# The last feed-forward's up-projection with low and high activation rows in one matmul record

## The chip, the cores and the metric

The kernel runs on one core of one Trainium2 chip. The metric is the device time of one execution in microseconds (us). Three executions of the kernel before took 1815.92, 1816.70 and 1816.97 us; their median, 1816.7 us, is the time before.

## What is computed

Two layers of a trunk over 256 latent tokens (`x`) and 256 context tokens (`xc`), width 1024, float32. Each layer is a half-step feed-forward, two token mixers (windowed attention and a short gated convolution) merged into one projection, and a second half-step feed-forward. All sub-layers are shifted, scaled and gated by a conditioning vector. The reference, cut to what matters here:

```
D_MODEL, D_FF, SEQ, CTX_LEN, DEPTH = 1024, 2816, 256, 256, 2

def swiglu(h, wi, wo):
    a, g = jnp.split(h @ wi, 2, axis=-1)       # value a, gate g
    return (jax.nn.silu(g) * a) @ wo

# in trunk_layer, the second feed-forward of a layer:
x = x + 0.5 * mod[:, 8] * swiglu(modulate(rmsnorm(x, norm_w[2]), mod[:, 6], mod[:, 7]), ffn2_wi, ffn2_wo)
if not last:
    ...                                         # the same for the context tokens xc

return rmsnorm(x, final_norm_w)                 # after both layers
```

The last feed-forward (second of layer 1) runs over the 256 latent tokens alone. The change touches its first product only, `h @ ffn2_wi[1]`, 1024 by 5632.

## The kernel before, in words

Every float32 product is made of three float32r products. A weight tile is split into a high part `wH` (rounded to float32r by ScalarE) and a low part `wL` (the remainder, by VectorE), an activation into `hH` and `hL`, and the result is wH x hH + wH x hL + wL x hH, summed in PSUM. `triple` (lines 590 to 596) writes these three matmuls: line 594 is wH x hH, line 595 is wH x hL, line 596 is wL x hH.

Weights stream from HBM in pieces of 128 x 1024 float32 (512 KB) through a ring of four slots: SyncE loads `raw`, ScalarE's `hi` (line 1086) writes `wH`, VectorE's `lo` (line 1391) writes `wL`, TensorE multiplies. Semaphores count pieces: `hi_done`, `lo_done`, and `w_used` when TensorE has finished one. `hi` of a piece waits until the piece four before it is used.

In a feed-forward (`ffn`, `ffn_act`, `ffn_dve`; f = 3 is the last one, v = 5 its normalised input, t = 256 tokens), the first product is made in 11 groups of two 128-row tiles of value and gate. A group is four pieces: j = 0 value, channels 0 to 511 of the width; j = 1 gate, the same channels; j = 2 value, channels 512 to 1023; j = 3 gate. The value goes to PSUM banks 0 and 1, the gate to banks 2 and 3. A piece is 4 chunks of channels x 2 tiles x 3 matmuls = 24 matmuls of 256 columns (`columns_piece`). The first group is written by `opening`, which follows the normalisation chunk by chunk and interleaves the pieces j = 2 and j = 3. The ten other groups are TensorE's loop (`group`).

Each group is evacuated while TensorE is in the next one. ScalarE copies the value banks to `T[:, 0:2]` (`value_evac`, line 1206, semaphore `a_out`) and puts the gate banks through Silu into `T[:, 2:4]` (`silu_evac`, line 1187, semaphore `g_silu`). VectorE multiplies (`product`, line 1615), ScalarE rounds the product to `GH` (line 1194), VectorE writes the remainder `GL` (line 1623). TensorE's waits that bear on this are in `group`: `a_out` of the group before ahead of piece j = 0, and `g_silu` of the group before ahead of piece j = 1.

ScalarE's order in a group is: hi of piece j = 2, hi of piece j = 3, Silu and rounding of the group before, hi of the next two pieces, value copies. VectorE's is: lo of j = 2, lo of j = 3, product and remainder of the group before, lo of the next two pieces. Both orders are written out by hand and each engine keeps its order.

After the last group, TensorE goes straight into the second product (`rows_piece`, pieces of `ffn2_wo`, results in eight banks, operands `GH` and `GL`). Its first two pieces are already converted; its third, on ScalarE's queue, stands behind the last Silu, the last rounding and `root_table`, a one-element square root (line 1095) that brings the table for the final normalisation.

The place of an activation row in SBUF is chosen by `LEAD` (16 columns, 64 bytes) and `SHORT_AT` (112 columns, 448 bytes). Counted from the start of the region that `h_lead`, `nearH` and `hN` share, a 512-column row of `hH` begins at 64 bytes past a multiple of 2048, a 256-column row at 64 + 448 = 512 bytes past one, and a row of `nearH` (used by layer 1's mixers) at a multiple of 2048. `GH` begins 64 bytes past a multiple of 512; its 256-column halves (columns 0 and 256) therefore do too.

## Time and profile before

| | |
|---|---|
| median of three executions | 1816.7 us |
| the profiled execution, its own time | 1811.83 us |
| its span, first to last instruction | 1809.7 us |
| TensorE matmul busy | 1791.7 us (99%) |
| VectorE busy | 1155.0 us (64%) |
| ScalarE busy | 704.8 us (39%) |
| granted TensorE clock | 1.000 |
| groups 2 to 11 of the last first product | 1631.2 to 1740.9 us of the span |

The profile shows one execution. Busy time of an engine counts its instructions; matmuls are pipelined, so that each record lasts longer (0.28 us for 256 columns) than the distance to the next start, and the pace of TensorE is read from starts. A row of the timeline has the start in us from the span's start, the duration in us, engine, line, operation, output<-inputs with shapes, and the count when equal instructions were merged; brackets hold the idle time before it and what ended it. PE is TensorE, ACT ScalarE, DVE VectorE, PEld TensorE's weight load.

### The profile page before, as it was taken

Reading aid. Unit: us, or ns where it says so; the run is one execution under the profiler, and the core shown is the slowest. Engines: PE = TensorE matmul, PEld = TensorE weight load, DVE = VectorE, ACT = ScalarE, POOL = GpSimd, SP = SyncE. Lnnn points to the kernel's source line nnn. Section 1 sums busy time; section 2 is a strip of 40 time slices with the busy share of each in tenths; the row PEclk is TensorE's granted clock in tenths of the full one; section 3 lists DMA queues with packets and bytes.
Section 4 is the critical chain, followed back from the end, with each engine's and each line's share of the span. In section 5 each row is a group of like instructions: output and inputs, shape, how many; then the busy total and the mean of one; then the engine's idle time right before and its main releaser. Section 6 shows DMA issues by size and latency. Waiting matters only on the chain.

```text
span 1809.7 us, 26047 instructions
## 1 busy us (share of the span) xinstructions
PE 1791.7 (99%) x9993; PEld 1541.8 (85%) x9993; DVE 1155.0 (64%) x1503; ACT 704.8 (39%) x1111; POOL 99.8 (6%) x174
## 2 busy tenths in 40 slices
PE   9999999999999999999999999999999999999998
PEld 6888888898888889888888898888888889999998
DVE  5888737656564266888738668888322587676554
ACT  3433332146344324433332144333321475556553
POOL 0110001010000001000001010100000100000000
PEclk9999999999999999999999999999999999999999
DMA  9766427423222223666427436664232245546653
GB/s 336 239 196 195 143 93 253 130 71 107 79 71 82 86 85 132 192 195 194 143 90 256 131 119 191 191 195 149 94 105 93 71 145 143 149 148 208 193 192 115
DMA packets 187892, 271.48 MB, mean 150 GB/s; under 512 B 25388, under 2 KB 154908, under 8 KB 187804
## 3 DMA queue, kind: packets, MB, share of 16 engines
q1 hardware_dynamic: 168912, 202.74, 36.6%
q0 software_dynamic: 18432, 67.12, 12.1%
q8 instruction: 63, 1.03, 0.2%
q10 hardware_dynamic: 460, 0.39, 0.1%
q14 instruction: 25, 0.20, 0.0%
HBM read 269.16 MB, written 1.05 MB: 149 GB/s over the span
## 4 chain that ended last, share of the span: by engine, by line
PE 92%; DVE 4%; ACT 1%; SPq 1%; issue 1%; DMA 1%; DVEq 0%; ACTq 0%
PE ps L594 23%; PE ps L595 23%; PE ps L596 23%; PE scored L594 3%; PE scored L596 2%; PE scored L595 2%; PE turned L594 2%; PE turned L595 2%; PE turned L596 2%; PE ps L655 2%; PE ps L669 2%; PE ps L659 2%; DVE wL L1391 1%; PE turned L968 1%; SPq L437 1%; PE scored L937 1%
## 5 line engine op out<-in xcount | busy, mean ns | idle before, releaser
L1391 DVE TENSOR_TENSOR wL<-raw,wH 128x1024 fp32r<-128x1024 f32 x362 | 441.2, 1223 | 453.1 <-ACT wH L1086 452.4
L1086 ACT ACTIVATE wH<-raw 128x1024 fp32r<-128x1024 f32 x364 | 383.1, 1057 | 660.1 <-PE ps L596 647.4
L594 PE MATMUL ps<-hH,wH 128*128 128x512 f32 (+1 forms) x1592 | 580.1, 364 | 0.6 <-ACT T L1187 0.6
L595 PE MATMUL ps<-hL,wH 128*128 128x512 f32 (+1 forms) x1592 | 578.1, 363 | 0.0
L596 PE MATMUL ps<-hH,wL 128*128 128x512 f32 (+1 forms) x1592 | 578.0, 363 | 0.0
L594 PEld LDWEIGHTS ps<-hH,wH 128*128 128x128 f32 x1592 | 298.9, 188 | 51.8 <-issue 3.6
L596 PEld LDWEIGHTS ps<-hH,wL 128*128 128x128 f32 x1592 | 298.9, 188 | 48.3
L595 PEld LDWEIGHTS ps<-hL,wH 128*128 128x128 f32 x1592 | 298.9, 188 | 47.0
L594 PE MATMUL ps<-GH,wH 128*128 (+2 forms) x376 | 131.5, 350 | 0.0
L596 PE MATMUL ps<-GH,wL 128*128 (+2 forms) x376 | 131.2, 349 | 0.0
L595 PE MATMUL ps<-GL,wH 128*128 (+2 forms) x376 | 131.2, 349 | 0.0
L1442 DVE SCALAR_TENSOR_TENSOR acc<-adaC,cact,acc 128x1024 f32<-128x1024 f32 x96 | 118.8, 1279 | 0.0
L1206 ACT ACTIVATE T<-ps 128x512 f32<-128x512 f32 (+1 forms) x88 | 43.1, 542 | 154.3 <-PE ps L596 149.2
L1194 ACT ACTIVATE GH<-T 128x512 f32 (+3 forms) x88 | 49.4, 580 | 96.7 <-DVE T L1615 96.7
L594 PEld LDWEIGHTS ps<-GH,wH 128*128 128x128 f32 x376 | 70.8, 188 | 9.4
L596 PEld LDWEIGHTS ps<-GH,wL 128*128 128x128 f32 x376 | 70.7, 188 | 9.4
L595 PEld LDWEIGHTS ps<-GL,wH 128*128 128x128 f32 x376 | 70.8, 188 | 9.3
L569 POOL TENSOR_TENSOR T<-T 128x256 f32<-128x256 f32 x30 | 23.0, 767 | 966.3 <-ACT T L1091 965.4
L1615 DVE TENSOR_TENSOR T<-T 128x512 f32<-128x512 f32 (+1 forms) x88 | 50.8, 618 | 31.2 <-ACT T L1187 31.2
L1442 DVE SCALAR_TENSOR_TENSOR acc<-adaW,cact,acc 128x1024 f32<-128x1024 f32 x56 | 69.3, 1277 | 0.0
L594 PE MATMUL ps<-nearH,wH 128*128 128x256 f32 x240 | 68.2, 284 | 0.0
L655 PE MATMUL ps<-hH,wH 128*128 128x256 f32 (+1 forms) x208 | 64.6, 330 | 2.9 <-ACT hH L1110 2.1
(247 smaller groups left out, 2523.7 us busy)
## 6 DMA issues: line engine op xcount, KB each, us to landing
raw<-in_ffn_wi SPq DMA_DIRECT2D x176, 512.0 KB, 3.7
raw<-in_ffn_wo SPq DMA_DIRECT2D x88, 512.0 KB, 3.5
raw<-in_w_in SPq DMA_DIRECT2D x60, 512.0 KB, 3.9
adaC<-in_w_ada POOLq DMA_DIRECT2D x48, 512.0 KB, 4.6
adaW<-in_w_ada POOLq DMA_DIRECT2D x32, 512.0 KB, 4.6
adaA<-in_w_ada POOLq DMA_DIRECT2D x24, 512.0 KB, 4.4
adaB<-in_w_ada POOLq DMA_DIRECT2D x24, 512.0 KB, 4.7
raw<-in_w_out SPq DMA_DIRECT2D x16, 512.0 KB, 3.4
```

Source lines behind the costliest of these rows:

```text
L594: mm(dst, wa, ra, start=start, stop=False, **kw)
L595: mm(dst, wa, rb, start=False, stop=False, **kw)
L596: return mm(dst, wb, ra, start=False, stop=stop, **kw)
L655: mm(ps[banks(j) + b][:, cols], wH[:, s, w], h_of(v)[0][:, kk, rows], start=(kk == 0 and cols.start == 0), stop=False, skip_group_check=True)
L659: mm(ps[banks(j) + b][:, cols], wL[:, s, w], h_of(v)[0][:, kk, rows], start=False, stop=False, skip_group_check=True)
L669: last = mm(ps[banks(j) + b][:, cols], wH[:, s, weights(j, kk % 4, b)], h_of(v)[1][:, kk, rows], start=False, stop=(kk == DC - 1), skip_gr ...
L1086: av(wH[:, s, :], raw[:, s, :], ACT.Copy).then_inc(hi_done, 1)
L1194: av(dst, T[:, 2 + b, 0:t], ACT.Copy).then_inc(g_hi, 1)
L1206: av(T[:, b, 0:t], ps[b][:, 0:t], ACT.Copy).then_inc(a_out, 1)
L1391: tt(wL[:, s, :], raw[:, s, :], wH[:, s, :].bitcast(F32), ALU.subtract).then_inc(lo_done, 1)
L1442: stt(dst[:, v, :], src, cact[:, v, k:k + 1], dst[:, v, :], ALU.mult, ALU.add).then_inc(acc_step, 1)
L1615: tt(T[:, 2 + b, 0:t], T[:, 2 + b, 0:t], T[:, b, 0:t], ALU.mult).then_inc(g_prod, 1)
```

## The change

Only v = 5, the input of the last feed-forward, is concerned. Its high and low rows go into one tensor `hN` in the place of `nearH` and `nearL`: `hPair[:, 0]` holds the low rows, `hPair[:, 1]` the high rows. Counted from the region's start, a low row begins 64 bytes past a multiple of 2048, and a high row, 4080 columns or 16320 bytes further, at a multiple of 2048.

In the ten looped groups, `pair_piece` takes the place of `columns_piece`. wH meets low and high row in one matmul of 512 columns, whose result fills a bank: low part in columns 0 to 255, high part in columns 256 to 511. wL x high row is a matmul of 256 columns on the bank's upper half. A piece is 8 + 8 = 16 matmuls instead of 24. The first group (`opening`) keeps its matmuls but writes its parts to the same two halves.

The two halves are added afterwards. ScalarE copies the lower half to the idle upper columns of `T` (`value_evac`, `gate_low`), and VectorE adds PSUM's upper half to it (`value_sum`, `gate_sum`). `a_out` is now counted by VectorE's add, and Silu reads the sum in `T` instead of PSUM. TensorE's waits are unchanged. The diff, cut to its core:

```diff
@@ -166,6 +166,9 @@
+        with ExitStack() as r:
+            r.enter_context(nc.sbuf_tensor("pair_lead", [P, LEAD], F32))
+            hN = r.enter_context(nc.sbuf_tensor("hN", [P, 2, DC * TOK - LEAD], F32R))
...
+        hPair = hN[:, :, 0:(2 * DC - 1) * SEQ].rearrange("p s (k t) -> p s k t", t=SEQ)
...
+        a_low, g_low, g_sum = sem("a_low"), sem("g_low"), sem("g_sum")
...
+        def h_row(v, part, m, hf):
+            if v == 5:
+                return hPair[:, 1 - part, 2 * m]
+            return h_of(v)[part][:, m, h_span(v, hf)]
...
@@ opening(), chunk() @@
+                    apart = v == 5
+                    hcols = slice(SEQ, TOK) if apart else cols
+                    hrow = hPair[:, 1, 2 * kk] if apart else h_of(v)[0][:, kk, rows]
+                    lrow = hPair[:, 0, 2 * kk] if apart else h_of(v)[1][:, kk, rows]
-                            mm(ps[banks(j) + b][:, cols], wH[:, s, w], h_of(v)[0][:, kk, rows], start=(kk == 0 and cols.start == 0), stop=False,
+                            mm(ps[banks(j) + b][:, hcols], wH[:, s, w], hrow, start=(kk == 0 and cols.start == 0), stop=False,
...
-                            last = mm(ps[banks(j) + b][:, cols], wH[:, s, weights(j, kk % 4, b)], h_of(v)[1][:, kk, rows],
+                            last = mm(ps[banks(j) + b][:, cols], wH[:, s, weights(j, kk % 4, b)], lrow,
...
+            def pair_piece(n0, j, banks, kh, i):
+                s = (n0 + j) % RING
+                pe.wait_ge(lo_done, i * 4 + (n0 + j + 1))
+                for k in range(4):
+                    kk = 4 * kh + k
+                    for b in range(2):
+                        w = slice(k * 2 * P + b * P, k * 2 * P + (b + 1) * P)
+                        both = ps[banks + b].rearrange("p (s t) -> p s t", s=2)
+                        mm(both, wH[:, s, w], hPair[:, :, 2 * kk], start=(kk == 0), stop=False, skip_group_check=True)
+                        last = mm(both[:, 1], wL[:, s, w], hPair[:, 1, 2 * kk], start=False, stop=(kk == DC - 1),
+                                  skip_group_check=True)
+                last.then_inc(w_used, 1)
...
@@ ffn(), group() @@
-                        columns_piece(n0, j, 2 * (j % 2), j // 2, t, i, span(t))
+                        if f == 3:
+                            pair_piece(n0, j, 2 * (j % 2), j // 2, i)
+                        else:
+                            columns_piece(n0, j, 2 * (j % 2), j // 2, t, i, slice(0, t))
...
@@ ScalarE @@
+            def gate_low(i):
+                for b in range(2):
+                    act.wait_ge(w_used, i * RING + (FIRST["wi2", 1] + 4))
+                    wait(act, g_sum, i * 2)
+                    av(T[:, 2 + b, SEQ:TOK], ps[2 + b][:, 0:SEQ], ACT.Copy).then_inc(g_low, 1)
...
             def silu_evac(f, t, i):
                 for b in range(2):
+                    if f == 3:
+                        act.wait_ge(g_sum, i * 2 + (b + 1))
+                        av(T[:, 2 + b, 0:t], T[:, 2 + b, 0:t], ACT.Silu).then_inc(g_silu, 1)
+                        continue
...
-                        av(T[:, b, 0:t], ps[b][:, 0:t], ACT.Copy).then_inc(a_out, 1)
+                        if f == 3:
+                            av(T[:, b, SEQ:TOK], ps[b][:, 0:SEQ], ACT.Copy).then_inc(a_low, 1)
+                        else:
+                            av(T[:, b, 0:t], ps[b][:, 0:t], ACT.Copy).then_inc(a_out, 1)
...
                 def group(i):
                     hi(n0, 2, i)
+                    if f == 3:
+                        gate_low(i - 1)
                     hi(n0, 3, i)
                     silu_evac(f, t, i - 1)
...
                 value_evac(i)
+                if f == 3:
+                    gate_low(i)
                 silu_evac(f, t, i)
...
@@ VectorE @@
+            def value_sum(n0, i):
+                for b in range(2):
+                    dve.wait_ge(a_low, i * 2 + (b + 1))
+                    dve.wait_ge(g_prod, i * 2 + 2 * GROUPS * 3)
+                    tt(T[:, b, 0:SEQ], ps[b][:, SEQ:TOK], T[:, b, SEQ:TOK], ALU.add).then_inc(a_out, 1)
+
+            def gate_sum(n0, i):
+                for b in range(2):
+                    dve.wait_ge(g_low, i * 2 + (b + 1))
+                    dve.wait_ge(g_lo, i * 2 + 2 * GROUPS * 3)
+                    tt(T[:, 2 + b, 0:SEQ], ps[2 + b][:, SEQ:TOK], T[:, 2 + b, SEQ:TOK], ALU.add).then_inc(g_sum, 1)
...
                 def group(i, j=None):
                     lo(n0, 2, i)
                     tile(j)
+                    if f == 3:
+                        gate_sum(n0, i - 1)
                     lo(n0, 3, i)
...
                     lo(n0, 5, i)
                     tile(None if j is None else j + 3)
+                    if f == 3:
+                        value_sum(n0, i)
...
                 lo(n0 + 4 * i + 5)
+                if f == 3:
+                    value_sum(n0, i)
+                    gate_sum(n0, i)
                 product(f, t, i)
```

How the instructions stand. First TensorE, at the start of a looped group's piece j = 1, before (`hH`, `hL` are high and low rows):

```order
L708 REGISTER_ALU [waits g_silu]
L594 MATMUL ps<-hH,wH 128x256 [waits lo_done]
L595 MATMUL ps<-hL,wH 128x256
L596 MATMUL ps<-hH,wL 128x256
L594 MATMUL ps<-hH,wH 128x256
```

and in the changed kernel (`hN` holds both; line 741 is the pair, line 742 is wL x high row):

```order
L735 REGISTER_ALU [waits g_silu]
L741 MATMUL ps<-hN,wH 128x512 [waits lo_done]
L742 MATMUL ps<-hN,wL 128x256
L741 MATMUL ps<-hN,wH 128x512
L742 MATMUL ps<-hN,wL 128x256
```

Three matmuls have become two over the same 768 columns; the wait ahead of the piece stays. Next ScalarE after the opening, before (line 1086 is `hi`, 1206 the value copy, 1187 Silu):

```order
L1206 ACTIVATE T<-ps 128x256 [waits w_used] x2
L1086 ACTIVATE wH<-raw 128x1024 [waits w_used,loaded0]
L1086 ACTIVATE wH<-raw 128x1024 [waits w_used,loaded1]
L1187 ACT_TABLE_LOAD [waits g_lo]
L1187 ACTIVATE T<-ps 128x256 [waits w_used]
L1187 ACTIVATE T<-ps 128x256 [waits g_lo,w_used]
```

and in the changed kernel (line 1118 is `hi`, 1250 the value's lower half, 1218 `gate_low`, 1226 Silu, 1237 the rounding):

```order
L1250 ACTIVATE T<-ps 128x256 [waits w_used] x2
L1118 ACTIVATE wH<-raw 128x1024 [waits w_used,loaded0]
L1218 ACTIVATE T<-ps 128x256 [waits w_used] x2
L1118 ACTIVATE wH<-raw 128x1024 [waits w_used,loaded1]
L1226 ACT_TABLE_LOAD
L1226 ACTIVATE T<-T 128x256 [waits g_sum] x2
L1237 ACTIVATE GH<-T 128x256 [waits g_prod] x2
```

Two gate copies stand between the two conversions, and Silu waits for VectorE's sum; the table load ahead of it waits for nothing. Last the end of the first product, VectorE and ScalarE of the changed kernel (line 1443 is `lo`, 1682 `value_sum`, 1689 `gate_sum`, 1667 the product; 1127 `root_table`):

```order
L1443 TENSOR_TENSOR wL<-raw,wH 128x1024 [waits hi_done] x2
L1682 TENSOR_TENSOR T<-ps,T 128x256 [waits g_prod,a_low] x2
L1689 TENSOR_TENSOR T<-ps,T 128x256 [waits g_lo,g_low] x2
L1667 TENSOR_TENSOR T<-T 128x256 [waits a_out,g_silu] x2
L1675 TENSOR_TENSOR GL<-T,GH 128x256 [waits g_hi] x2
```

```order
L1218 ACTIVATE T<-ps 128x256 [waits g_sum,w_used] x2
L1226 ACTIVATE T<-T 128x256 [waits g_sum] x2
L1237 ACTIVATE GH<-T 128x256 [waits g_prod] x2
L1127 ACT_TABLE_LOAD
L1127 ACTIVATE root<-epsT 128x1
```

Before, the same place of ScalarE was:

```order
L1206 ACTIVATE T<-ps 128x256 [waits w_used] x2
L1187 ACTIVATE T<-ps 128x256 [waits g_lo,w_used] x2
L1194 ACTIVATE GH<-T 128x256 [waits g_prod] x2
L1095 ACT_TABLE_LOAD
L1095 ACTIVATE root<-epsT 128x1
```

A copy on ScalarE and an add on VectorE have come between the last gate matmul and Silu, ahead of everything that follows on ScalarE.

## Rows read from the trace of the kernel before

**Rows 1.** The page: busy times, and the chain that ended last.
```profile
PE 1791.7 (99%) x9993; PEld 1541.8 (85%) x9993; DVE 1155.0 (64%) x1503; ACT 704.8 (39%) x1111; POOL 99.8 (6%) x174
...
PE 92%; DVE 4%; ACT 1%; SPq 1%; issue 1%; DMA 1%; DVEq 0%; ACTq 0%
```

**Rows 2.** Timeline of TensorE, first and last record of four unbroken stretches.
```profile
380.20 0.28 PE L595 MATMUL scored<-GL,wH 128*128 128x256 f32 x1
...
387.88 0.28 PE L596 MATMUL ps<-GH,wL 128*128 128x256 f32 x1
...
1312.60 0.39 PE L594 MATMUL scored<-GH,wH 128*128 128x512 f32 x1
...
1334.14 0.39 PE L596 MATMUL ps<-GH,wL 128*128 128x512 f32 x1
...
1450.90 0.39 PE L655 MATMUL ps<-nearH,wH 128*128 128x512 f32 x1
...
1453.23 0.63 PE L669 MATMUL ps<-nearL,wH 128*128 128x512 f32 x2
...
1645.60 0.28 PE L596 MATMUL ps<-hH,wL 128*128 128x256 f32 x1
...
1740.80 0.28 PE L596 MATMUL ps<-hH,wL 128*128 128x256 f32 x1
```

**Rows 3.** Timeline after the opening: VectorE, ScalarE, TensorE.
```profile
1618.09 0.87 DVE L1468 SCALAR_TENSOR_TENSOR T<-X,normA,scored 128x256 f32<-128x256 f32 x2 [0.64 <-PE scored L843]
...
1628.88 2.36 DVE L1391 TENSOR_TENSOR wL<-raw,wH 128x1024 fp32r<-128x1024 f32 x2 [0.47 <-ACT wH L1086]
...
1630.05 0.66 ACT L1206 ACTIVATE T<-ps 128x256 f32<-128x256 f32 x2 [0.26 <-PE ps L669]
1630.60 2.01 ACT L1086 ACTIVATE wH<-raw 128x1024 fp32r<-128x1024 f32 x2
1632.63 1.28 ACT L1187 ACT_TABLE_LOAD   x1
1633.92 0.66 ACT L1187 ACTIVATE T<-ps 128x256 f32<-128x256 f32 x2
...
1631.21 0.28 PE L594 MATMUL ps<-hH,wH 128*128 128x256 f32 x1
...
1634.71 0.38 PE L594 MATMUL ps<-hH,wH 128*128 128x256 f32 x1 [0.62 <-ACT T L1187]
```

**Rows 4.** Timeline of a looped group: ScalarE, VectorE, TensorE.
```profile
1643.19 1.06 ACT L1086 ACTIVATE wH<-raw 128x1024 fp32r<-128x1024 f32 x1 [1.11 <-PE ps L596]
1644.16 0.64 ACT L1187 ACTIVATE T<-ps 128x256 f32<-128x256 f32 x2
1645.99 0.77 ACT L1194 ACTIVATE GH<-T 128x256 f32 x2 [1.19 <-DVE T L1615]
...
1645.71 0.28 PE L594 MATMUL ps<-hH,wH 128*128 128x256 f32 x1
```

**Rows 5.** Timeline at the end of the first product: ScalarE, VectorE, TensorE.
```profile
1741.11 0.66 ACT L1187 ACTIVATE T<-ps 128x256 f32<-128x256 f32 x2 [2.06 <-PE ps L596]
1741.99 0.75 ACT L1194 ACTIVATE GH<-T 128x256 fp32r<-128x256 f32 x2 [0.21 <-DVE T L1615]
1742.76 1.28 ACT L1095 ACT_TABLE_LOAD   x1
...
1744.16 3.89 ACT L1086 ACTIVATE wH<-raw 128x1024 fp32r<-128x1024 f32 x4
...
1741.53 0.76 DVE L1615 TENSOR_TENSOR T<-T 128x256 f32<-128x256 f32 x2 [3.48 <-ACT T L1187]
...
1745.24 4.63 DVE L1391 TENSOR_TENSOR wL<-raw,wH 128x1024 fp32r<-128x1024 f32 x4 [2.04 <-ACT wH L1086]
...
1746.24 0.28 PE L596 MATMUL ps<-GH,wL 128*128 128x256 f32 x1
...
1746.52 0.39 PE L594 MATMUL scored<-GH,wH 128*128 128x256 f32 x1
```

14 lines of the change are left out of this document (10 added, 4 removed).

## The prediction, made before the changed kernel was run

> **What bounds the kernel now.** I read the page first: TensorE is busy 99% of the span, and the chain that ended last runs 92% through it [rows 1]. So a microsecond taken from TensorE's pace is gained in full, and every microsecond that TensorE waits is lost in full; work on ScalarE and VectorE costs something only where TensorE waits for its end. Hence two questions: does the new form of the matmuls change TensorE's pace, and do the copies and adds reach TensorE's waits?
>
> For the pace I read the timeline of TensorE, from start to start over unbroken stretches [rows 2]. In the stage of the change, from 1645.60 to 1740.80 us, stand 35 pieces of 24 matmuls, 840 records of 256 columns: 95.20 / 840 = 113.3 ns each, with no wait anywhere. Records of 512 columns on `GH`, 95 of them from 1312.60 to 1334.14, take 226.7 ns: exactly twice as much. The other two stretches show that the pace depends on where the moving rows begin. 64 records of 256 columns on `GH`'s halves, which begin 64 bytes past a multiple of 512, take (387.88 - 380.20) / 64 = 120.0 ns. Ten records of 512 columns on `nearH`, at multiples of 512, take (1453.23 - 1450.90) / 10 = 233 ns. The step between fast and slow is 6.7 ns in both widths, with opposite preferences: the 256-column records are quick at a multiple of 512, the 512-column ones at 64 bytes past it.
>
> For the waits I read the timeline of all engines at the three places where TensorE meets the evacuation: after the opening [rows 3], in a looped group [rows 4], and at the change to the second product [rows 5].
>
> **TensorE's own work.** The ten looped groups have 40 pieces of 8 (chunk, tile) combinations: 320 times, three records of 256 columns become one of 512 and one of 256. By the rows: 3 x 113.3 = 340.0 ns before, 226.7 + 113.3 = 340.0 ns after. The gain of having a third fewer records and weight loads is 0.0 us, since the rows show a cost per column and none per record. It is bounded from both sides by the step of 6.7 ns. Below: if the step is paid once per record, a pair has two instead of three and takes 333.3 ns, 320 x -6.7 ns = -2.1 us. Above: the 512-column record is a mixture that no row shows. Its low half begins at the place that is bad for 256 columns and good for 512, its high half at a multiple of 512. If it costs 233 ns, the change costs +2.1 us; if the wL record is slowed as well (120.0 ns), +4.3 us. I take 0.0, because the low row comes first, and both widths on record with that beginning show the same 2 x 6.7 ns above the columns' own time at the granted 2.4 GHz: 120.0 - 106.7 and 226.7 - 213.3.
>
> The Trainium skill ("TensorE: Matmul & The Clock Gate", section "Back-to-back issue gap") gives a full-speed record N / 2.4 ns plus a fixed 2.5 ns, whatever its width. By that rule 24 records of 256 columns would take 2.62 us, and the 16 new ones 0.02 us less, an estimate of -0.8 us over 40 pieces. The rows do not bear it out: the excess over N / 2.4 is 6.7 ns at 256 columns and 13.3 ns at 512, so it is not fixed. The measured rows decide, and the sum does without it.
>
> In the opening, 32 low-row records of 256 columns move from a multiple of 512 to 64 bytes past one: 0 to 32 x 6.7 ns = 0.2 us, taken as 0.1 us.
>
> **The start of the loop.** Before, ScalarE copied the value at 1630.05, converted two pieces (2.01 us), loaded Silu's table (1.28 us) and did Silu at 1633.92 in 0.66 us; TensorE, held by `g_silu`, went on at 1634.71, 0.13 us after Silu's end [rows 3]. Two things are added.
> - The value. TensorE's loop opened at 1631.21, half a microsecond after the copies' end. Now VectorE must add too, but its queue is busy with two conversions until 1628.88 + 2.36 = 1631.24. Two adds of 256 columns take 0.76 us by the product's pair [rows 5], or 0.87 us by the pair with a PSUM operand at 1618.09 [rows 3]. They end at 1632.0 to 1632.1, so the loop opens 0.9 us late, and its first piece ends 0.9 us late, at about 1634.8.
> - The gate. Two copies now stand between the two conversions. Back-to-back copies start 0.66 - 0.38 = 0.28 us apart, so the second conversion, the table load and Silu come 0.56 us later. Silu's sum is ready by then: VectorE's next conversion ends at about 1633.2, both sums at 1634.0, and the table load waits for nothing. Silu then ends at 1634.58 + 0.56 = 1635.14, or 0.1 us later if reading SBUF makes the pair 0.77 us as in the rounding pair [rows 4]. TensorE goes on at 1635.3 instead of 1634.7.
>
> The two overlap, because the late first piece fills the time in which TensorE would have waited for Silu: +0.6 us in all.
>
> **The nine looped boundaries.** In a group the gate's last matmul releases ScalarE at 1643.19; conversion, Silu at 1644.16, Silu's end at 1644.80. TensorE comes to the piece that needs `g_silu` at 1645.71 [rows 4] and, by the lag above, wants Silu to have ended by 1645.58. Now two copies precede the conversion: +0.56 us, Silu ends at 1645.36, or at 1645.49 with the SBUF pair's 0.77 us. The wait counts are computed in registers inside the loop, which may hold the first copy for another 0.1 us. So 0.2 us of cover at best and none at worst. I put 0 to 0.15 us on each of nine boundaries (0 to 1.4 us) and take 0.05 us, 0.4 us in all. The value has more cover: ScalarE's copies begin one whole piece (24 x 0.1133 = 2.72 us) before TensorE wants the bank, and copies and adds need about 1.3 us. What is queued behind the new instructions, conversions of pieces two or more ahead moves by about 0.6 us; those pieces were converted more than a piece before their use.
>
> **The end.** After the last gate matmul ScalarE went Silu 1741.11, rounding 1741.99, table 1742.76, conversions from 1744.16, and VectorE's remainder of the second product's third piece at 1745.24 took until 1746.47. TensorE started its last matmul before that piece at 1746.24 and should have gone on 0.11 us later, but started at 1746.52 [rows 5]. So this chain already ends last, and nothing covers more. Ahead of it now come a copy and an add. From the first instruction on ScalarE to VectorE's took 1741.53 - 1741.11 = 0.42 us, from VectorE's to ScalarE's next 1741.99 - 1741.53 = 0.46 us; Silu starts 0.88 us later, and everything behind it too. With a PSUM operand (0.48 us instead of 0.42) it is 0.94. +0.9 us, in full. After it TensorE is bound by its own pace again, so nothing gives it back.
>
> **Sum.** 0.0 + 0.1 + 0.6 + 0.4 + 0.9 = +2.0 us. The profiled execution took 1811.83 us (span 1809.7) and would take 1813.8. It lies 4.9 us below the median, and the same difference on the median of 1816.7 gives 1818.7 us.
>
> **Rivals.**
> - The mixed record is slow. The two runs of rows, or the low row's place, cost the pair one or two steps: +2.1 or +4.3 us more, 1820.8 to 1823.0 us, slower than before by over 0.2%. For it: `nearH` at 233 and `GH`'s halves at 120.0 ns, and that no row shows a record with a jump in its middle. Against it: the equal excess of both widths at the low row's beginning. It decides from 1.6 us, that is from 5 ns a pair.
> - The step is paid per record, so that a third fewer records help. -2.1 us against the +2.0 of the waits: 1816.6 us, no change. For it: 113.3 is one step above 106.7. Against it: 226.7 is two steps above 213.3.
> - ScalarE misses TensorE in every group, because copies, register steps and the sum's way through VectorE are longer than worked out: 0.3 to 0.5 us on nine boundaries instead of 0.05, +2.3 to +4.1 us, 1821.0 to 1822.8 us. Against it: each term is a measured pair. It decides from 0.23 us a boundary.
> - The kernel gets faster by over 0.2%. That needs a pair to fall by 17 ns, to 323 ns for 768 columns, of which 320 are the columns' time at 2.4 GHz. The weight loads would have to be what sets the pace at 256 columns, and the 512-column records deny that: at twice the columns and the same load they cost exactly twice.
>
> **Numbers.** Forecast 0.55; slow record 0.22; step per record 0.14; a miss in every group 0.07; faster 0.02. A difference of 0.2% is 3.6 us, about what a measurement of this kernel can tell from no change. Forecast and step per record are within it (0.69), the two slow rivals nearly wholly beyond (0.28 of 0.29), which makes 0.70 and 0.28, and 0.02 is faster. The range goes from the step per record with small waits, 1816.0 us, to the slow record between one and two steps up, 1822.5 us.
>
> **What would show it.** In the changed profile: 16 records a piece with starts 2.72 us from piece to piece (340 ns a pair; 333 or 347 and above speak for a rival). One wait of TensorE at the loop's opening of about 0.9 us, and a shorter one than 0.6 us at the piece behind it. No wait, or waits below 0.15 us, at the nine others. A wait of about 1.1 us instead of 0.17 at the third piece of the second product. Two pairs of copies at 0.66 us and two pairs of adds at 0.76 to 0.87 us in each group. The prediction would be wrong if a pair is off by more than 5 ns, or if TensorE waits for Silu or the value sum by more than 0.25 us in the loop.

## The result, and the profile after

The changed kernel takes 1817.95 us (median of 22 executions, 1815.41 to 1819.95); the kernel before, run beside it, takes 1815.85 us (22 executions, 1811.88 to 1818.53). The measured ratio is 1.0019, with a 95% interval of 1.0013 to 1.0025: 2.4 to 4.5 us slower, about the 0.2% that was called no change. The two medians alone stand 2.1 us apart (1.0012), outside that interval: the times of both kernels fall into groups a few us apart (more on this below), so that one figure for the difference depends on how they are weighed. The forecast was 1818.7 us.

The profiled execution took 1815.58 us (span 1813.5), 3.8 us more than the profiled one of before. The page after has, for [rows 1]:

```profile
PE 1795.6 (99%) x9673; PEld 1532.3 (84%) x9673; DVE 1171.4 (65%) x1547; ACT 711.7 (39%) x1133; POOL 99.5 (5%) x174
...
PE 91%; DVE 4%; ACT 2%; SPq 1%; issue 1%; DMA 1%; DVEq 0%; ACTq 0%
```

TensorE has 320 records fewer (9993 to 9673) and yet is busy 3.9 us longer. VectorE has 44 instructions more, ScalarE 22. What decides is TensorE's pace, which its timeline shows between two pairs of the loop (columns as before; a pair is a 512-column record and the 256-column one behind it):

```profile
1648.84 0.39 PE L741 MATMUL ps<-hN,wH 128*128 128x512 f32 x1
1649.07 0.28 PE L742 MATMUL ps<-hN,wL 128*128 128x256 f32 x1
1649.19 0.40 PE L741 MATMUL ps<-hN,wH 128*128 128x512 f32 x1
...
1738.98 0.39 PE L741 MATMUL ps<-hN,wH 128*128 128x512 f32 x1
```

From 1648.84 to 1738.98 are 260 pairs: 90.14 / 260 = 346.7 ns a pair, where three records of [rows 2] made 340.0. A piece takes 2.773 us instead of 2.720. No wait interrupts these pieces, and the next view says that the clock is not the reason. It is the busy time in the window from 1631 to 1741 us, after and before (columns: window, length; busy us and instructions of TensorE, weight loads, VectorE, ScalarE, GpSimd; granted clock, DMA share, GB/s):

```profile
1631.00:1741.00 110.00, 109.14 (x630) 95.89 (x629) 78.62 (x121) 66.45 (x119) 0.00 (x0) 1.00 0.63 192
```

```profile
1631.00:1741.00 110.00, 109.38 (x965) 109.19 (x964) 63.74 (x81) 60.96 (x101) 0.00 (x0) 1.00 0.65 200
```

The granted clock is 1.00 (2.4 GHz) in both, and DMA is as busy. TensorE issues 630 records instead of 965 in the same time, which is some 315 pairs of 768 columns against 322 threes.

The start of the loop, answering to [rows 3]; timeline of ScalarE, VectorE and TensorE:

```profile
1630.29 0.66 ACT L1250 ACTIVATE T<-ps 128x256 f32<-128x256 f32 x2 [0.34 <-PE ps L684]
...
1631.26 0.40 PE L684 MATMUL ps<-hN,wH 128*128 128x256 f32 x2
1631.31 0.75 DVE L1682 TENSOR_TENSOR T<-ps,T 128x256 f32<-128x256 f32 x2
1631.78 0.66 ACT L1218 ACTIVATE T<-ps 128x256 f32<-128x256 f32 x2
...
1632.19 0.49 PE L741 MATMUL ps<-hN,wH 128*128 128x512 f32 x1 [0.54 <-DVE T L1682]
...
1633.40 1.28 ACT L1226 ACT_TABLE_LOAD   x1
...
1634.70 0.72 ACT L1226 ACTIVATE T<-T 128x256 f32<-128x256 f32 x2
...
1635.55 0.50 PE L741 MATMUL ps<-hN,wH 128*128 128x512 f32 x1 [0.32 <-ACT T L1226]
```

The value sum ends at 1632.06 and TensorE opens the loop 0.13 us later; the two matmuls merged in the row at 1631.26 start 0.11 us apart, so 0.7 us is lost here. Silu ends at 1635.42 and TensorE goes on at 1635.55, after a shorter wait than before (0.32 us instead of 0.62 in the brackets).

A looped group, answering to [rows 4]:

```profile
1643.87 0.28 PE L742 MATMUL ps<-hN,wL 128*128 128x256 f32 x1
...
1644.27 0.66 ACT L1218 ACTIVATE T<-ps 128x256 f32<-128x256 f32 x2 [1.25 <-PE ps L742]
...
1644.78 0.76 DVE L1689 TENSOR_TENSOR T<-ps,T 128x256 f32<-128x256 f32 x2 [0.50 <-ACT T L1218]
1644.82 1.06 ACT L1118 ACTIVATE wH<-raw 128x1024 fp32r<-128x1024 f32 x1
...
1645.77 0.72 ACT L1226 ACTIVATE T<-T 128x256 f32<-128x256 f32 x2
...
1646.65 0.28 PE L742 MATMUL ps<-hN,wL 128*128 128x256 f32 x1
1646.76 0.39 PE L741 MATMUL ps<-hN,wH 128*128 128x512 f32 x1
```

The record at 1643.87 ends the gate. The first copy starts 0.12 us after it has ended, where copies outside the loop start 0.04 us after (the 0.1 us that the prediction allowed for the registers). Conversion and Silu follow; Silu ends at 1646.49, and TensorE would be held until 1646.62 by the lag of 0.13 us. It wants the result at 1646.76, so 0.14 us of cover is left and nothing is lost.

The end of the first product, answering to [rows 5]:

```profile
1744.03 0.66 ACT L1218 ACTIVATE T<-ps 128x256 f32<-128x256 f32 x2 [2.11 <-PE ps L742]
1744.91 0.75 ACT L1226 ACTIVATE T<-T 128x256 f32<-128x256 f32 x2 [0.22 <-DVE T L1689]
1745.82 0.75 ACT L1237 ACTIVATE GH<-T 128x256 fp32r<-128x256 f32 x2 [0.16 <-DVE T L1667]
1746.59 1.28 ACT L1127 ACT_TABLE_LOAD   x1
...
1747.99 3.89 ACT L1118 ACTIVATE wH<-raw 128x1024 fp32r<-128x1024 f32 x4
...
1749.07 3.50 DVE L1443 TENSOR_TENSOR wL<-raw,wH 128x1024 fp32r<-128x1024 f32 x3 [2.04 <-ACT wH L1118]
...
1749.37 0.28 PE L607 MATMUL ps<-GH,wL 128*128 128x256 f32 x1
1750.35 0.38 PE L605 MATMUL scored<-GH,wH 128*128 128x256 f32 x1 [0.70 <-DVE wL L1443]
```

Silu starts 1744.91 - 1744.03 = 0.88 us later than the copy that took its place, the whole chain behind it is late by that, and TensorE stands from 1749.37 to 1750.35, 0.98 us from start to start, against 0.28 before. The wait itself is 0.87 us instead of 0.17, less than the 1.1 us that the prediction named as a sign: the second product's first two pieces ran at 2.83 us each instead of 2.72, which took 0.21 us out of the wait and cost nothing.

The stage cut at the ends of pieces, in us (worked out from the traces). It begins two pieces ahead of the end of the last projection and ends two pieces ahead of the end of the second product; the second product's last two pieces, which are written apart from the others, took 5.44 us in both kernels:

| part | before | after | difference |
|---|---|---|---|
| end of the projection, normalisation, opening | 22.15 | 22.27 | +0.12 |
| first two pieces of the loop | 6.340 | 6.956 | +0.616 |
| other 38 pieces of the loop | 103.360 | 105.384 | +2.024 |
| second product, first three pieces | 8.460 | 9.365 | +0.905 |
| second product, the next 17 pieces (408 records) | 46.240 | 46.240 | 0.0 |
| sum | 186.55 | 190.22 | +3.67 |

The pace has 40 x 0.0533 = 2.13 us of it, 0.107 in the first two pieces, so the waits at the loop's start cost 0.51.

### The profile page after: what moved, and what is told of

Same layout as the page of the kernel before. It is cut to its first block, busy times and chain, and to the rows that moved or that the text cites. A ratio compares the mean times of both kernels' runs of the same rounds, so it can differ in the third digit from the quotient of the medians.

```text
span 1813.5 us, 25567 instructions
## 1 busy us (share of the span) xinstructions
PE 1795.6 (99%) x9673; PEld 1532.3 (84%) x9673; DVE 1171.4 (65%) x1547; ACT 711.7 (39%) x1133; POOL 99.5 (5%) x174
## 4 chain that ended last, share of the span: by engine, by line
PE 91%; DVE 4%; ACT 2%; SPq 1%; issue 1%; DMA 1%; DVEq 0%; ACTq 0%
PE ps L605 21%; PE ps L606 21%; PE ps L607 21%; PE ps L741 4%; PE scored L605 2%; PE scored L606 2%; PE scored L607 2%; PE turned L606 2%; PE turned L607 2%; PE turned L605 2%; PE ps L742 2%; PE ps L670 2%; PE ps L684 2%; PE ps L674 2%; DVE wL L1443 1%; PE turned L1000 1%
## 5 line engine op out<-in xcount | busy, mean ns | idle before, releaser
L605 PE MATMUL ps<-hH,wH 128*128 128x512 f32 (+1 forms) x1272 | 491.8, 387 | 0.0
L606 PE MATMUL ps<-hL,wH 128*128 128x512 f32 (+1 forms) x1272 | 490.0, 385 | 0.0
L607 PE MATMUL ps<-hH,wL 128*128 128x512 f32 (+1 forms) x1272 | 489.9, 385 | 0.0
L605 PEld LDWEIGHTS ps<-hH,wH 128*128 128x128 f32 x1272 | 238.9, 188 | 51.1 <-issue 3.6
L607 PEld LDWEIGHTS ps<-hH,wL 128*128 128x128 f32 x1272 | 238.9, 188 | 47.8
L606 PEld LDWEIGHTS ps<-hL,wH 128*128 128x128 f32 x1272 | 238.9, 188 | 47.2
L741 PE MATMUL ps<-hN,wH 128*128 128x512 f32 x320 | 111.2, 394 | 0.9 <-DVE T L1682 0.5
L1252 ACT ACTIVATE T<-ps 128x512 f32<-128x512 f32 x66 | 35.9, 595 | 137.5 <-PE ps L607 132.8
L742 PE MATMUL ps<-hN,wL 128*128 128x256 f32 x320 | 89.4, 279 | 0.0
L741 PEld LDWEIGHTS ps<-hN,wH 128*128 128x128 f32 x320 | 60.0, 187 | 14.4 <-DVE wL L1443 1.4
```

What stands on the lines that cost most here:

```text
L605: mm(dst, wa, ra, start=start, stop=False, **kw)
L606: mm(dst, wa, rb, start=False, stop=False, **kw)
L607: return mm(dst, wb, ra, start=False, stop=stop, **kw)
L741: mm(both, wH[:, s, w], hPair[:, :, 2 * kk], start=(kk == 0), stop=False, skip_group_check=True)
L742: last = mm(both[:, 1], wL[:, s, w], hPair[:, 1, 2 * kk], start=False, stop=(kk == DC - 1), skip_group_check=True)
```

## Experiments

Twelve kernels ran, all but two of them once, with a profile. They ran on four chips: p1 and e1 to e3 on one, p2, e5 and e6 on a second, p3 and e7 to e9 on a third, p4 on a fourth. Beside them the kernel before took 1818.52 us, 1818.42 us, 1812.17 to 1818.84 us (19 executions, 15 of them from 1813.75 to 1814.77) and 1812.38 us. The times of the single runs are thus not compared; the table gives what the timeline shows of the same stage. "Of three" are records of 256 columns, "pair" is a 512-column and a 256-column record. The fourth column is the time of one of the 38 pieces from the third on. The last column is pieces 4 to 20 of the second product, 408 records of 256 columns in every kernel.

| kernel | matmuls of the loop | ns a pair or three | us a piece | third piece of second product, us | pieces 4 to 20, us |
|---|---|---|---|---|---|
| before | of three | 340.0 | 2.720 | 3.02 | 46.24 |
| after | pair | 346.7 | 2.773 | 3.71 | 46.24 |
| p1 (before, with a probe behind its end) | of three | 353.3 | 2.827 | 2.81 | 46.24 |
| p2 (the same) | of three | 353.3 | 2.827 | 2.89 | 48.05 |
| p3 (the same) | of three | 340.0 | 2.720 | 3.00 | 46.24 |
| p4 (after, with a probe) | pair | 346.7 | 2.773 | 3.72 | 46.24 |
| e1 | pair, no sums | 346.7 | 2.773 | 2.89 | 48.05 |
| e2 | of three, with sums | 353.3 | 2.827 | 3.90 | 46.24 |
| e3 | pair at 0 | 353.3 | 2.827 | 3.71 | 46.24 |
| e5 | pair at 512 | 353.3 | 2.827 | 3.69 | 46.24 |
| e6 | of three at 512, with sums | 353.3 | 2.827 | 3.71 | 46.24 |
| e7 | of three, halves apart, no sums | 353.3 | 2.827 | 2.88 | 48.05 |
| e8 | as after, table later | 346.7 | 2.773 | 2.83 | 48.05 |
| e9 | as before, table later | 340.0 | 2.720 | 2.72 | 46.24 |

**p1: the pace by itself.** Behind the end of the kernel before, stretches of 36 to 48 matmuls on rows of constants, each entered by four small ones.

```diff
+                for what in (lambda: three(16, 128, SEQ), lambda: three(16, 16, SEQ), lambda: three(12, 16, TOK),
+                             lambda: three(12, 0, TOK), lambda: pair(18, 16, far - 16), lambda: pair(18, 0, far),
+                             ...):
+                    apart()
+                    what()
```

> The kernel before, with a row of test stretches on TensorE behind its output's last transposes, each 12 to 18 records or pairs, parted by four 2-column matmuls; weights are those of ring slot 2 (64 bytes past a multiple of 512), moving rows are constants in the region of hH. Stretches: (1) three records of 256 columns at 512 bytes, (2) the same at 64 bytes, (3) records of 512 columns at 64, (4) the same at 0, (5) pairs with low at 64 and high at 0 as in the change, (6) low 0 high 0, (7) low 64 high 64, (8) low 0 high 64, (9) low and high side by side from 64, (10) side by side from 0, (11) as 5 but two 512-column records and then two of 256, (12) as 5 with weights at a multiple of 512, (13) and (14) as 1 and 2 with such weights. Theory PLACE (the low row's start, 64 bytes past a multiple, is a bad one beside weights that start there too): 1 at 113.3 ns a record, 2 at 120.0, 3 at 226.7, 4 at 233; pair 5 at 346.7 ns, pair 6 at 340 or less, 7 and 8 at 346.7 or more; and 12 and 13, 14 differ from 5, 1, 2, because what counts is the distance to the weights. Theory JUMP (the 512-column record pays 6.7 ns for its second run of rows): 5, 6, 7, 8 all at 346.7, 9 and 10 at 340. Theory RECORD (two widths in turn upset the weight loads): 5 to 10 all at 346.7, 11 different.

The single widths came out as [rows 2] had them: 256 columns take 113.3 ns at 512 bytes and 120.0 at 64; 512 columns take 226.7 ns at 64 and 233.3 at 0. The pair of the change took 346.7. In the timeline of p1, the last records of three at 512 bytes, then the pair:

```profile
1813.69 0.28 PE L798 MATMUL turned<-probeM,wL 128*128 128x256 f32 x1
...
1816.07 0.28 PE L798 MATMUL turned<-probeM,wL 128*128 128x256 f32 x1
...
1843.73 0.28 PE L813 MATMUL turned<-probeM,wL 128*128 128x256 f32 x1
...
1848.23 0.28 PE L813 MATMUL turned<-probeM,wL 128*128 128x256 f32 x1
```

(1816.07 - 1813.69) / 21 = 113.3 ns a record, 340.0 for three; (1848.23 - 1843.73) / 13 = 346.2, and 346.7 from the unrounded starts. So 226.7 and 113.3 do not add up when the two alternate. Low and high row side by side, without a jump, took 353.3 from either place: the jump in the middle of the record is not what costs. Pairs at (0, 0) took 353.3, (64, 64) 346.7, (0, 64) 350.0. None of them reached 340.

Three more stretches bear on the readings. Two 512-column records and then two of 256 columns took 350 to 351 ns for a pair's columns, so fewer changes of width did not bring the cost down. The pair of the change with weights that begin at a multiple of 512 bytes took 350 ns. Three records of 256 columns beside such weights took 120.0 ns a record at 512 bytes and 117.8 at 64: each was run once, but 120.0 at 512 bytes is neither of the values found there beside the change's weights (113.3 and 117.8). So the weights' place seems to count too, and not the moving rows' alone, as [rows 2] were read.

**e1: the form without the sums.** Pairs as in the change, but Silu and the value copy read the upper half alone (wH x low row is left out of the result in ten groups and the opening); no copy of the lower half, no add.

```diff
-                        act.wait_ge(g_sum, i * 2 + (b + 1))
-                        av(T[:, 2 + b, 0:t], T[:, 2 + b, 0:t], ACT.Silu).then_inc(g_silu, 1)
+                    half = slice(SEQ, TOK) if f == 3 else slice(0, t)
+                    av(T[:, 2 + b, 0:t], ps[2 + b][:, half], ACT.Silu).then_inc(g_silu, 1)
```

> The changed kernel's matmuls with the evacuation of the kernel before: ScalarE reads the upper half of each bank only, and nothing is added, so wH x low row is left out of the result. All theories of the pace expect pieces of 2.773 us as in the change (+2.1 us over 40 pieces). If the sum of the prediction is right about the waits, TensorE's wait at the loop's opening is gone, the one behind it is 0.6 us as before or a little less, the third piece of the second product comes 2.93 to 3.02 us after the second (3.71 in the change), and the profiled execution is about 1.5 us below the changed kernel's 1815.6: 1814.1.

The pair stays at 346.7 ns, so the pace belongs to the form and not to what the copies and adds do on ScalarE, VectorE and PSUM. The start (2.778 and 3.554 us, less the pace's 0.107: -0.12 against before) and the wait at the third piece (0.06 us) are no longer than before. So the 0.5 and 0.9 us are the sums'. Yet the execution took 1816.70 us where 1814.1 was expected, mainly because pieces 4 to 20 of the second product, with code as before, took 48.05 us instead of 46.24 (and the opening 0.11 us more than in the change):

```profile
1750.00 0.28 PE L607 MATMUL scored<-GH,wL 128*128 128x256 f32 x1
...
1790.28 0.28 PE L607 MATMUL turned<-GH,wL 128*128 x1
```

342 records in 40.28 us, 117.8 ns each. The trace after has there:

```profile
1750.69 0.28 PE L607 MATMUL scored<-GH,wL 128*128 128x256 f32 x1
...
1790.48 0.28 PE L607 MATMUL ps<-GH,wL 128*128 x1
```

351 records in 39.79 us, 113.4 ns. A pace of 117.8 ns was in no expectation.

**e2 and e3: the sums alone, and another place.** e2 keeps halves, places and sums and cuts each 512-column record in two; e3 has the pair, with both rows at multiples of 2048.

```diff
-                        mm(both, wH[:, s, w], hPair[:, :, 2 * kk], start=(kk == 0), stop=False, skip_group_check=True)
+                        mm(both[:, 1], wH[:, s, w], hPair[:, 1, 2 * kk], start=(kk == 0), stop=False, skip_group_check=True)
+                        mm(both[:, 0], wH[:, s, w], hPair[:, 0, 2 * kk], start=False, stop=False, skip_group_check=True)
```

> The changed kernel with three records of 256 columns again (wH x high row and wL x high row to the upper half, wH x low row to the lower), its places of the rows and its copies and sums kept. Theory PLACE: the low row's record at 64 bytes costs 120.0 ns, so pieces take 2.77 us, the same as with the 512-column record. Theories JUMP and RECORD: 113.3 ns a record, pieces of 2.72 us, and the execution 2.1 us below the changed kernel. Waits as in the change under all: 0.8 us at the loop's opening, 0.3 behind it, the late third piece of the second product.

> The changed kernel with the low rows moved by 64 bytes, so that low and high rows both begin at a multiple of 512. Theory PLACE: a pair takes 340 ns or less, pieces 2.72 us or less, 2.1 us below the changed kernel (1813.5 in the profiled execution). Theories JUMP and RECORD: 346.7 ns as in the change, same time. By the 512-column rows at a multiple of 512 (233 ns) 346.7 would also come out, and then PLACE is told from the others by the sums-only kernel alone.

e2 has the waits of the change (3.639 and 3.354 us at the start, 3.90 at the third piece) and 353.3 ns for three records; e3 has the waits as well and 353.3 ns a pair. No theory had these paces (2.77 or 2.72 us a piece in e2, 340 or 346.7 ns in e3). Both are slower than the change's form in the change's place. At this point the sums or the place seemed to cost a step; the next runs took that back.

**p2: more places.** Another 28 stretches in the manner of p1.

> The kernel before with a second row of test stretches behind its last transposes, weights as in the change (64 bytes past a multiple of 512): three records of 256 columns at 0, 128, 192, 256, 320, 384, 448 and 544 bytes; records of 512 columns at 128, 256, 384 and 512; and sixteen pairs of a 512-column and a 256-column record, (low, high) in bytes: (512, 512), (64, 512), (512, 64), (64, 128), (64, 192), (64, 320), (64, 448), (128, 0), (192, 0), (320, 0), (448, 0), (512, 0), (320, 320), (448, 448), (448, 512), (128, 128). Theory DISTANCE (what counts is the distance of the moving rows' start from the weights' start, as the first stretches at 120.0 with both starts equal suggest): some place of the pair gives 340 ns or 333 ns, best where high begins at 512 as the fast 256-column records do. Theory RECORD (a pair of two widths costs 26.7 ns over its columns wherever it lies): nothing under 346.7.

Single records of 256 columns took 117.8 to 120.0 ns at every place tried from 0 to 544 bytes, of 512 columns 228.9 (128, 384) or 233.3 (256, 512). 512 bytes was not among the places of the stretches, but the loop of p2's own kernel has its rows there and took 117.8 too. Of 16 pairs of places none was under 346.7: four there, the others 348.8 to 353.3. So DISTANCE failed: the pair never had 340. Each place was tried once, and p3 will show that one place can give two values, so the differences between places in p1 and p2 are not shown to be those of place.

**e5 and e6: the best place of before.** The rows of the change moved to 512 bytes, with the pair (e5) and with three records (e6, the cut of e2).

```diff
-            r.enter_context(nc.sbuf_tensor("pair_lead", [P, LEAD], F32))
-            hN = r.enter_context(nc.sbuf_tensor("hN", [P, 2, DC * TOK - LEAD], F32R))
+            r.enter_context(nc.sbuf_tensor("pair_lead", [P, LEAD + SHORT_AT], F32))
+            hN = r.enter_context(nc.sbuf_tensor("hN", [P, 2, DC * TOK], F32R))
```

> The changed kernel with low and high rows both at 512 bytes past a multiple of 2048, the place that the 256-column records had before the change. Theory DISTANCE: the wL record of a pair is as fast as before (113.3), the pair takes 340 ns and the pieces 2.72 us. Theory RECORD: 346.7 ns or more, pieces of 2.77 us or more. Waits at the start and end of the stage as in the change under both.

> As the previous kernel, but with three records of 256 columns: the matmuls and places of the kernel before, the copies and sums of the change. All theories expect pieces of 2.72 us, as in the kernel before, so that only the waits are left: the stretch from the last piece of the output projection to the last piece of all is 186.55 us in the kernel before and 190.22 in the change; here 186.55 + 0.5 at the loop's opening + 0.9 at the second product's third piece = 188.0 us, and no wait at the nine looped boundaries (the sum of the prediction had 0.4).

e5 had 353.3 ns a pair, as RECORD allowed and DISTANCE did not. e6 failed its expectation: with the three records, width and place of before, it ran at 353.3 and not at 340, and its stage took 192.49 us, not 188.0. Place alone does not fix the pace.

**e7: only the halves.** The kernel before, with the low row's product in the lower half of the bank and the two others in the upper, which alone is read (wH x low row is left out of the result in ten groups).

> The kernel before, three records of 256 columns at the places of before; the looped groups alone write the low row's product to the lower half of the bank and the two high-row products to the upper half, and the evacuation reads the upper half (so wH x low row is left out of the result in ten groups). No copy or add is added. LOCK: 38 pieces at 2.720 us as before, total from the last output projection about 186.6 us. DEST: 2.827 us, as in the variant with the sums and the rows at before's places, total about 190.6 us. The first two pieces, the end of the product and the second product stay as before either way, unless the second product inherits the slow pace (then +1.8 us, as where no wait stood at its third piece).

The 38 pieces took 2.827 us, as DEST expected and LOCK did not; the stage took 192.61 us, since the second product was slow as well. But the timeline of e7 shows the change of pace inside one kernel, between two pieces of the same form with a wait between:

```profile
1631.12 0.28 PE L715 MATMUL ps<-hH,wH 128*128 128x256 f32 x1
...
1633.73 0.28 PE L717 MATMUL ps<-hH,wL 128*128 128x256 f32 x1
1634.62 0.38 PE L715 MATMUL ps<-hH,wH 128*128 128x256 f32 x1 [0.61 <-ACT T L1195]
...
1635.07 0.28 PE L715 MATMUL ps<-hH,wH 128*128 128x256 f32 x1
...
1740.01 0.28 PE L715 MATMUL ps<-hH,wH 128*128 128x256 f32 x1
```

Ahead of the wait, 23 steps in 2.61 us: 113.3 ns. Behind it, 891 steps in 104.94 us: 117.8 ns, through all the loop, and on through the second product. So the halves alone do not bring the slower pace; p1 and p2, with the banks as before, change at the same wait.

**p3: how a stretch is entered.** Stretches of one kind, entered by 1 to 5 small matmuls, or by 1 or 3 and a wait; "lower", "upper" and "in turn" are the halves of the bank written.

```diff
+                for entry in (1, 2, 3, 4, 5, -1, -3):
+                    for ends in ((0, 0, 0), (1, 1, 1), (1, 0, 1)):
+                        apart(entry)
+                        three(12, 128, SEQ, ends)
+                    apart(entry)
+                    pair(15, 16, far - 16)
```

> The kernel before, with 28 stretches of TensorE matmuls put behind its end (the result is not touched). 21 of them are 36 records of 256 columns at 512 bytes (three matmuls on one weight pair, as in the kernel before), 7 are 15 pairs of a 512-column record (low row at 64 bytes, high row at 0) and a 256-column one. They differ in how TensorE enters them (1, 2, 3, 4 or 5 small matmuls of two columns ahead, or 1 or 3 of them and then a wait), and the 256-column ones in the half of the PSUM bank written: lower, upper, or upper, lower, upper in turn. Theory LOCK (the 256-column pace has two values, 113.3 and 117.8 ns, and a stretch keeps the one it was entered in): within one destination some entries give 113.3 and others 117.8, and the pairs give 346.7 for some and up to 353.3 for others, never 340. Theory DEST (the half written decides): 113.3 for both fixed halves at every entry, 117.8 where the half alternates, at every entry. If the pairs give 340.0 at some entry, the pace that the prediction took is to be had, and the change's loss there is one of entry and not of form.

| entry | lower | upper | in turn | pair |
|---|---|---|---|---|
| 1 | 117.8 | 117.8 | 117.8 | 346.7 |
| 2 | 117.8 | 113.3 | 117.8 | 353.3 |
| 3 | 117.8 | 113.3 | 113.3 | 353.3 |
| 4 | 117.8 | 113.3 | 117.8 | 353.3 |
| 5 | 117.8 | 113.3 | 113.3 | 353.3 |
| 1 and a wait | 113.3 | 113.3 | 113.3 | 346.7 |
| 3 and a wait | 117.8 | 117.8 | 117.8 | 346.7 |

(ns a record or pair, over the last twelve records.) Each kind has both values, and with each destination both occur, so the half written does not decide. Threes have 340.0 or 353.3, the pair has 346.7 or 353.3. This is what LOCK expected in every point, and DEST failed. In the timeline of p3, a pair's stretch of each value:

```profile
1818.98 0.28 PE L817 MATMUL turned<-probeM,wL 128*128 128x256 f32 x1
...
1823.83 0.28 PE L817 MATMUL turned<-probeM,wL 128*128 128x256 f32 x1
...
1880.38 0.28 PE L817 MATMUL turned<-probeM,wL 128*128 128x256 f32 x1
...
1885.32 0.28 PE L817 MATMUL turned<-probeM,wL 128*128 128x256 f32 x1
```

Fourteen pairs in 4.85 us (346.4) and in 4.94 us (352.9). Moreover, p1, p2 and p3 hold the kernel before itself, with the same code up to its second product. p3's loop ran at 2.720 us a piece; p1's and p2's at 2.827. The busy times of p2's window say the same (columns as above), 929 records where the profile before had 965, at the same granted clock:

```profile
1631.00:1741.00 110.00, 109.39 (x929) 109.20 (x929) 62.75 (x81) 59.98 (x99) 0.00 (x0) 1.00 0.62 191
```

So the loop of the kernel before has two speeds of its own, 38 x 0.107 = 4.05 us apart, and the loops of e2, e6 and e7 at the slower one say nothing against sums, place or halves; nor does the pair's slower value in e3 and e5 speak against their places. The two slow loops (p1, p2) and the quick ones (p3, e9) ran on different chips, so the chip is a rival that no run tests. It is not all: on the chip of p3, the ten executions of e9 fall into two groups as well.

**e8 and e9: the table load later.** In the changed kernel (e8) and in the kernel before (e9) the square root stands behind the second product's four conversions, three rounds each.

```diff
-                if f == 3:
-                    root_table()
...
+                if f == 3:
+                    root_table()
```

> The changed kernel with one move: the one-element square root that brings ScalarE's table (1.28 us) stands behind the four conversions of the second product instead of ahead of them. Theory of the end (the chain copy, add, Silu, product, rounding, table, conversion, remainder ends last at the second product's third piece): the wait there shrinks from 1.0 us to 0.1 or none, the third piece takes 2.72 to 2.83 us instead of 3.71, total 189.2 to 189.4 us instead of 190.2. If no wait is left there at all, the second product may be entered at the slow pace (117.8 ns a record) and keep it, as where the halves' copies were missing: then +1.8 us at its end and a total of about 191.1. Against the kernel before: +0.15% (or +0.25% with the slow pace).

> The kernel before with the same move of the square root. The wait of 0.17 to 0.3 us at the second product's third piece goes: the piece takes 2.72 us instead of 3.02, total 186.25 instead of 186.55, -0.3 us or 0.02%, below what the timing tells. Rival: the slow pace of 117.8 ns is not reached from here, since the first product runs at 113.3 and nothing disturbs it. If that is wrong, the second product takes 48.05 us instead of 46.24 and the kernel is 1.5 us slower.

The chain at the end is shown by this: without the 1.28 us the wait is gone, and the third piece takes 2.826 us in e8 (3.712) and 2.720 in e9 (3.020). e8 gives it back twice over, as the expectation had it for this case: the second product was entered at 117.8 ns, as in the change, and no wait came: 48.05 us for pieces 4 to 20, total 191.13 instead of 190.22. In e9 the stage took 186.38 us, 0.17 less than before. Timed, e8 is 1.0012 of before (1.0003 to 1.0022), e9 0.9998 (0.9983 to 1.0012). e8 against the change is known from the traces alone. e9 is no measurable gain; its ten executions were seven from 1811.5 to 1812.3 us and three from 1818.5 to 1819.1.

**p4: repeated entries, on the changed kernel.** Six repetitions of two entries (1 or 3 small matmuls and a wait) for threes and pairs.

> The changed kernel, with 24 stretches of TensorE matmuls behind its end (the result is not touched): six times over, 36 records of 256 columns at 512 bytes entered by one small matmul and a wait, 15 pairs (low row at 64 bytes, high row at 0) entered the same way, and both again entered by three small matmuls and a wait. The probe before gave 113.3 ns and 346.7 ns at the first entry, 117.8 and 346.7 at the second, and the kernel before, as it ran ahead of the three probes, had its ten groups at 113.3 ns once and at 117.8 twice with the same code. Theory ENTRY (the instructions ahead of a stretch decide its pace): six equal values in each of the four sets, and the changed kernel's own loop at 346.7 ns a pair as before (38 pieces of 2.773 us). Theory CHANCE (the moment decides, by something that the instructions do not fix): both values, 113.3 and 117.8, 346.7 and 353.3, within a set, and the loop at either 2.773 or 2.827 us a piece. Neither theory has a pair at 340.0 ns.

All twelve stretches of threes ran at 113.3 ns a record and all twelve of pairs at 346.7 (one at 346.5). Within an execution the same entry gives the same pace. All that ENTRY expected came. Yet the entry with 3 had given 117.8 in p3, on another chip and behind another kernel. So neither theory is enough alone: something outside the instructions of the entry has a part in it, and it was constant over this execution. The loop had 2.773 again. No pair of the probes or loops was under 346.5.

## Why the prediction was right in its number, and where it was wrong

- **TensorE's own work, 0.0 us: wrong, measured +2.13 against the profile before.** The mechanism was weighed rightly as a step of 6.7 ns, and this is the first of the two sizes in the rival of the slow mixed record: one step a pair, 320 x 6.7 ns. The failed sentence is "the equal excess of both widths at the low row's beginning". The widths' excess was right in uniform stretches (p1) and does not add up where both widths stand together: 26.7 ns over the 320.0 of 768 columns instead of 20.0. The mechanism behind the extra step was not found; the jump (p1: pairs without it took 353.3) and the sums (e1) are excluded, and halving the changes of width did not help (p1).
- **A second fault in the same step: [rows 2] were read as the kernel's pace.** 113.3 ns was one of two values. Against the loop of p1 and p2 the pair gains 40 x 0.0533 = 2.13 us instead of losing it. If executions of before are spread over both, the term's mean lies between, and 0.0 is near it by accident. The 22 times of before are in keeping with this: eight from 1811.9 to 1813.1 us, eleven from 1815.8 to 1817.0. The stage of p1 is 4.25 us longer than that of the profile before, of p2 6.03, which from 1811.83 gives 1816.1 and 1817.9. This fits, but no execution of before in the upper group was profiled without a probe, and two groups are not enough: 15 of the 19 executions beside e9 lie from 1813.75 to 1814.77 us. A quick loop with a slow second product would give 1811.83 + 1.81 = 1813.6 us, and 0.2 us more for its last two pieces, yet no trace has that. The changed kernel has two groups of times as well, six from 1815.4 to 1816.4 us and sixteen from 1817.6 to 1820.0; the profiled one is in the lower, and what the upper ones do differently was not seen (all four loops of this form in this place had 346.7).
- **The number was right by luck.** From profile to profile the kernel lost 3.75 us; the forecast had 2.0, and the rival of one step, which came true, has 4.1, or 1820.8 us for the median. The 1817.95 measured is nearer to 1818.7 because the forecast was anchored to three executions of before (1815.92 to 1816.97) that all lie in its upper group, where 4.9 us were put down to the profile, while the 22 have their median at 1815.85.
- **The record count.** The Trainium skill ("TensorE: Matmul & The Clock Gate", section "Back-to-back issue gap") was cited for a fixed 2.5 ns a record. That section gives it for an isolated matmul and not for a stream with weight loads. The runs disagree with it more than the rows did: three records of 256 columns have 20.0 or 33.3 ns over their columns, two records with the same columns 26.7 or 33.3. Fewer records bought nothing that could be counted on.
- **The opening, 0.1 us.** 0.12 in these two profiles, from two pieces ahead of the projection's end. It scatters by more: 22.15 to 22.29 us in the six traces with the opening of before (p1 to p3, e7 and e9 among them), 22.27 to 22.40 in the five of the change (after, p4, e1, e2, e8). That is 0.0 to 0.2 us.
- **The start of the loop, 0.6 us: right.** 0.51. Loop opened 0.7 us late, made up in part at Silu. e1 had none of it.
- **The nine boundaries, 0.4 us: too much, 0.0.** A cover of 0.14 us was left. Copies and adds took 0.66 and 0.75 to 0.76 us, as worked out.
- **The end, 0.9 us: right.** 0.905. 0.88 for copy and add; e1 and e8 show it from both sides. The wait that was to show it was put too long (1.1 us, measured 0.87), since nobody expected the slower pace of the two pieces ahead of it.
- **Sum.** +2.0 forecast against the profile before, +3.8 measured; the missing 1.8 are the pace (+2.13), the boundaries (-0.4), the start (-0.1) and small differences ahead of the stage (+0.15).

Of the signs that were to show it, "340 ns a pair; 333 or 347 and above speak for a rival" spoke for the rival. The range held the time because it had been drawn to that rival's size.

## What to carry to other kernels

Matmul paces from uniform stretches did not add up here: a stage with two widths has a price of its own. A short probe behind the kernel's end can find it, but only if it is entered in several ways: p1's threes took 340.0 ns behind a loop that took 353.3, and p3's pair took 346.7 or 353.3 by its entry. Before a change worth a few ns a record is judged, look at the pace of the unchanged kernel in more than one execution, since one profile may show one of two values. A wait that is removed may also be what brought TensorE back to its quicker pace, so read the stretch behind it too (e8: 0.89 us won, 1.81 lost).

## What the runs showed of the hardware that was not expected

- Records of 256 columns with rows at 512 bytes run at 113.3 or 117.8 ns at the same granted clock of 1.00, in the same code. The loops show 340.0 or 353.3 ns for three, and the mixed pair 346.7 or 353.3 (stretches at other places also had values between).
- A stretch of one form keeps its value as long as TensorE is not held up: 891 steps at 117.8 in e7, and on through the second product (48.05 us) in e1, e7, e8 and p2. Behind a wait of about 0.9 us at the third piece it was 113.3 in all of six traces (after, e2, e3, e5, e6, p4), in five of them after 117.8. A wait of 0.8 us at the loop's second piece did the opposite in p1, p2 and e7, from 113.3 to 117.8, and nothing in before, p3 and e9. A hold-up of 60 ns at the third piece changed it from 117.8 to 113.3 in p1 (one step of 181 ns) and left it at 117.8 in p2, e1 and e7 (179, 176 and 168 ns).
- No hold-up is needed where the form changes. In e2 the pace went from 117.8 to 113.4 ns between the loop and the second product, with no step over 122 ns; 54 steps ahead and 44 behind:

```profile
1740.02 0.28 PE L742 MATMUL ps<-hN,wH 128*128 128x256 f32 x1
...
1746.38 0.28 PE L742 MATMUL ps<-hN,wH 128*128 128x256 f32 x1
...
1746.98 0.28 PE L605 MATMUL scored<-GH,wH 128*128 128x256 f32 x1
...
1751.97 0.28 PE L607 MATMUL ps<-GH,wL 128*128 128x256 f32 x1
```

- Repeated entries in one execution agree (p4, six of six in each of four sets), while the same entry differs between p3 and p4, and the same loop between p3 and p1, each time on different chips. What fixes it is open; several executions of one kernel on one chip, with a profile each, would be needed.
- The 512-column stages of the layers ran at 226.7 ns a record in all fourteen traces (5,004 to 5,016 starts each from which the mean over twelve steps is within 0.25 ns of it); 228.9 was found at 24 to 26 starts.
